# Sparse and block mixers staged among both projections, with shared transposes and one compression for both key groups

## What was changed

Both mixers go through `fused`. The columns of `w_in` are loaded in six chunks by need; the first two are followed by a lead (cells numbered -1), then each attention step is followed by its share of the remaining input cells and of the output cells. In the sparse mixer the selected and window keys are turned once per group into `keys_t`, the queries once per head into a slot of `qk`, and the compression makes 30 rows (both groups) of keys and then of values; the compressed keys are turned afterwards. Norm and rotation of the second four heads move among the attention steps.

```diff
+            "nsa": [[(D, HALF)], [(0, HALF)], [(D + 2 * KVW, KVW), (D + 4 * KVW, KVW)], [(D + 5 * KVW, KVW + 3 * H2)],
+                    [(D + 3 * KVW, KVW)], [(HALF, HALF)]],
+            "moba": [[(0, HALF)], [(D, HALF)], [(2 * D, HALF)], [(HALF, HALF)], [(D + HALF, HALF)],
+                     [(2 * D + HALF, HALF)]],
...
+            "nsa": [("in", 2, BOTH, -1, -1), ("in", 3, BOTH, -1, -1), ("in", 4, BOTH, -1, -1), ("in", 5, BOTH, 0, 8),
+                    ("out", 0, BOTH, 11, 13), ("out", 1, BOTH, 14, 16), ("out", 2, BOTH, 17, 19),
+                    ("out", 3, BOTH, 20, 22), ("out", 4, LOWER, 24, 24), ("out", 5, LOWER, 26, 26)],
+            "moba": [("in", 2, BOTH, -1, -1), ("in", 3, LOWER, -1, -1), ("in", 3, UPPER, 0, 0), ("in", 4, BOTH, 0, 1),
+                     ("in", 5, BOTH, 2, 6), ("out", 0, BOTH, 7, 7), ("out", 1, BOTH, 8, 8), ("out", 2, BOTH, 9, 9),
+                     ("out", 3, BOTH, 10, 10), ("out", 4, LOWER, 11, 11), ("out", 5, LOWER, 11, 11)],
...
@@ plan
...
+                for h, chunks_ in ((0, 3), (4, 6)):
+                    hs[h]["prep"], hs[h]["v_taken"] = True, chunks_
+                return hs
...
                 for h in range(H2):
-                    g = h // HPG
-                    hs.append(dict(q=h * DH2, k=("cmp", g), v=("cmp", g), dh=DH2, mask="cmp", y=h * DH2,
-                                   scale=SCALE2, gate=h, first=True))
-                    for n, br in ((2, 1), (4, 2)):
-                        hs.append(dict(q=h * DH2, k=("proj", D + n * kvw + g * DH2),
-                                       v=("proj", D + (n + 1) * kvw + g * DH2), dh=DH2, mask="causal",
-                                       y=h * DH2, scale=SCALE2, gate=br * H2 + h, first=False))
+                    g, at = h // HPG, len(hs)
+                    common = dict(q=h * DH2, dh=DH2, y=h * DH2, scale=SCALE2, slot=h % 2)
+                    for br in (1, 2):
+                        hs.append(dict(common, k=("keys", (br - 1) * KVG + g), mask="causal",
+                                       v=("proj", D + (2 * br + 1) * KVW + g * DH2), gate=br * H2 + h, first=br == 1))
+                    hs.append(dict(common, k=("cmp", g), v=("cmp", g), mask="cmp", gate=h, first=False))
+                    hs[at]["turn"] = True
+                hs[3 * HPG]["prep"] = True
                 return hs
+
+        def turns(h):
+            return "slot" not in h or "turn" in h
 
@@ TensorE
...
             def turn_qk(h):
                 kd = h.get("kd", h["dh"])
                 tiles = [proj[:, t, h["q"]:h["q"] + kd] for t in range(TT)]
-                if h["k"][0] != "cmp":
+                if h["k"][0] not in ("cmp", "keys"):
                     tiles += [rows_of(h["k"], t, kd) for t in range(TT)]
                 transposes(tiles, c["T"])
                 return c.up("T") - 1
...
                                   skip_group_check=True)
                         continue
                     w = P if h["mask"] and t == 0 else SEQ
-                    last = mm(S[:, t, 0:w], q, qk[0:kd, b, TT * P:TT * P + w], start=(t == 0), stop=True,
-                              skip_group_check=True)
+                    keys = keys_t[:, h["k"][1] // KVG, h["k"][1] % KVG, 0:w] if h["k"][0] == "keys" \
+                        else qk[0:kd, b, TT * P:TT * P + w]
+                    last = mm(S[:, t, 0:w], q, keys, start=(t == 0), stop=True, skip_group_check=True)
                 last.then_inc(s_full, 1)
...
                 if h["k"][0] == "cmp":
-                    tiles = [pr[:, b, t, 0:N_CMP] for t in range(TT)]
+                    tiles = [cmp_pr[:, h["k"][1], b, t, :] for t in range(TT)]
...
                     if h["k"][0] == "cmp":
-                        last = mm(O[:, t, 0:dh], pt[0:N_CMP, b, t * P:(t + 1) * P],
-                                  vc[0:N_CMP, h["v"][1], :], start=True, stop=True, skip_group_check=True)
+                        last = mm(O[:, t, 0:dh], pt[0:KVG * N_CMP, b, t * P:(t + 1) * P],
+                                  cmp_rows[0:KVG * N_CMP, 1, :], start=True, stop=True, skip_group_check=True)
                         continue
...
 
+                def compressed():
+
+                    at = KVG * N_CMP
+                    for s_, dst in ((0, S), (1, O)):
+                        for u in range(4):
+                            m = n + chunk_unit(kind, 4) + CHUNK_UNITS + 4 * s_ + u
+                            pe.wait_ge(unit_full[m % RING], 2 * LOADED * (m // RING + 1))
+                            for h in range(2):
+                                for j in range(4):
+                                    l = 8 * u + 4 * h + j
+                                    last = mm(dst[0:at, 0, 0:DH2], cmp_in[:, s_, l, :, :].rearrange("p g n -> p (g n)"),
+                                              ring[:, m % RING, h, j * P:(j + 1) * P], start=(l == 0), stop=(l == CMP_L - 1))
+                            last.then_inc(unit_used, 1)
+
+                def nsa_lead():
+
+                    dense([cell for cell in lead if cell[1] == 2])
+                    prepared()
+                    for s_ in range(2):
+                        transposes([proj[:, t, D + s_ * KVW + g_ * DH2:D + s_ * KVW + (g_ + 1) * DH2]
+                                    for g_ in range(KVG) for t in range(TT)], c["T"])
+                        c.up("T")
+                    dense([cell for cell in lead if cell[1] > 2])
+                    prepared()
+                    prepared()
+                    if base:
+                        pe.wait_ge(s_taken, base)
+                        pe.wait_ge(o_taken, base)
+                    compressed()
+                    prepared()
+                    for s_ in (2, 4):
+                        transposes([proj[:, t, D + s_ * KVW + g_ * DH2:D + s_ * KVW + (g_ + 1) * DH2]
+                                    for g_ in range(KVG) for t in range(TT)], c["T"])
+                        c.up("T")
+                    prepared()
+                    bank = t_open(c["T"])
+                    nc.tensor.transpose(bank[0:P, 0:KVG * N_CMP], cmp_rows[0:KVG * N_CMP, 0, :],
+                                        ident[0:KVG * N_CMP, 0:KVG * N_CMP]).then_inc(t_full, 1)
+                    copied(c["T"])
+                    c.up("T")
+
+                if kind == "nsa":
+                    nsa_lead()
+                else:
+                    dense(lead)
                 for step in range(n_heads + 4):
                     if step < n_heads:
                         h = heads[step]
...
-            def moba():
-                linear(ACT_PAIR, WIDTH["moba"])
-                prepared()
-                proj_complete()
-                attention(plan("moba"))
-                mixer_out(KT)
-
-            def nsa():
-                kvw = KVG * DH2
-
...
-                linear(ACT_PAIR, NSA_IN, after={2: turn_kv})
-                prepared()
-                proj_complete()
-                n = c["unit"]
-                for s in range(2):
-                    for u in range(4):
-                        m = n + 4 * s + u
-                        pe.wait_ge(unit_full[m % RING], 2 * LOADED * (m // RING + 1))
-                        for h in range(2):
-                            for j in range(4):
-                                l = 8 * u + 4 * h + j
-                                w = ring[:, m % RING, h, j * P:(j + 1) * P]
-                                if s == 0:
-                                    last = mm(S[:, 0, 0:KVG * N_CMP], w,
-                                              cmp_in[:, 0, l, :, :].rearrange("p g n -> p (g n)"),
-                                              start=(l == 0), stop=(l == CMP_L - 1))
-                                else:
-                                    for g in range(KVG):
-                                        last = mm(G[0:N_CMP, g, 0, 0:DH2], cmp_in[:, 1, l, g, :], w,
-                                                  start=(l == 0), stop=(l == CMP_L - 1))
-                        last.then_inc(unit_used, 1)
-                c["unit"] = n + 8
-                prepared()
-                attention(plan("nsa"))
                 mixer_out(KT)
 
@@ VectorE
...
             def moba(s):
-                linear(3 * D, proj, started.pop(s),
-                       {2: lambda: norm_rope("moba", (0, 1)), 4: lambda: norm_rope("moba", (2, 3))}, hook_first=(4,))
-                done()
-                attention(plan("moba"))
-                turn_out(KT)
+                n = c["unit"]
+
+                def lead(take):
+                    ahead(n + 3 * CHUNK_UNITS)
+                    norm_rope("moba", 0)
+                    take(2, 0)
+                    ahead(n + 3 * CHUNK_UNITS + 2)
+                    norm_rope("moba", 1)
+                    done()
+                    ahead(n + 4 * CHUNK_UNITS)
+                    take(2, 1)
+                    take(3, 0)
+
+                def second_q():
```

(129 more changed lines are left out.)

161 lines of the change are left out of this document (79 added, 82 removed).

## What the kernel has to compute

```python
def _nsa_mixer(h, w_in, ...):            # w_in: 1024 x 2584
    q, kc, vc, ks, vs, kw, vw, gates = split(h @ w_in)       # 1024, six times 256, 24
    q, kc, ks, kw = (rope(rms_norm(each head)))
    gates = sigmoid(gates)
    # 15 overlapping blocks of 32 positions, compressed by 32 matrices of 128 x 128
    kc = einsum('bnlgd,lde->bnge', kc[:, cidx] + cmp_pos[0], w_cmp[0])
    vc = einsum('bnlgd,lde->bnge', vc[:, cidx] + cmp_pos[1], w_cmp[1])
    o_c = softmax(q kc^T, finished blocks) vc
    o_s = softmax(q ks^T, causal in the selected blocks) vs   # at 256 positions all are selected
    o_w = softmax(q kw^T, causal, window 512) vw
    return (g0 * o_c + g1 * o_s + g2 * o_w) @ w_out           # w_out: 1024 x 1024

def _moba_mixer(h, w_in, ...):           # w_in: 1024 x 3072
    q, k, v = split(h @ w_in)
    q, k = (rope(rms_norm(each head)))
    return softmax(q k^T, causal) v @ w_out                   # one block holds all 256 positions
```

## The kernel as it stood

| | |
|---|---|
| time, median of 3 runs | 3565.32 us (3556.3 to 3566.18) |
| profiled execution | 3553.03 us, span 3551.3 us |
| TensorE (PE) busy | 3339.0 us, 94% |
| VectorE (DVE) busy | 1992.6 us, 56% |
| ScalarE (ACT) busy | 1644.4 us, 46% |
| chain that ended last | PE 80%, DVE 11%, ACT 3%, DMA 2% |
| sparse mixer | about 2117 to 2333 us of the span |
| block mixer | about 3222 to 3361 us of the span |

### Profiler output for the unedited kernel

One profiled execution on the slowest core, in us unless ns is written; L12 is line 12 of the kernel. 1 busy time (PEld: TensorE's weight loads), 2 busy tenths in 40 slices (PEclk: granted clock), 3 DMA queues, 4 the chain that ended last, 5 costly groups with the idle time before them and its releaser, 6 DMA issues.

```text
span 3551.3 us, 52163 instructions
## 1 busy us (share of the span) xinstructions
PE 3339.0 (94%) x19516; PEld 2890.8 (81%) x19516; DVE 1992.6 (56%) x2832; ACT 1644.4 (46%) x2477; POOL 202.2 (6%) x239
## 2 busy tenths in 40 slices
PE   7998999998999998999998999799969998999899
PEld 6976988976988977988977988688758877887697
DVE  5555556566556555656555655655555555556563
ACT  4444444444444445444443543544444446445553
POOL 1011000000000000001001011000000000001100
PEclk9998999998999999999998998899989999999999
DMA  6553555642655543555552655045514550555254
GB/s 200 188 181 97 183 178 185 193 149 79 190 182 185 187 140 107 172 189 177 187 187 77 196 175 167 13 160 184 178 48 166 187 168 1 168 194 178 78 190 154
DMA packets 399915, 551.98 MB, mean 155 GB/s; under 512 B 34960, under 2 KB 235744, under 8 KB 399744
## 3 DMA queue, kind: packets, MB, share of 16 engines
q1 hardware_dynamic: 395936, 536.10, 46.6%
q0 software_dynamic: 2976, 10.81, 0.9%
q10 hardware_dynamic: 832, 2.74, 0.2%
HBM read 548.47 MB, written 1.05 MB: 155 GB/s over the span
## 4 chain that ended last, share of the span: by engine, by line
PE 80%; DVE 11%; ACT 3%; DMA 2%; issue 1%; SPq 1%; POOL 0%; DVEq 0%; ACTq 0%; POOLq 0%
PE G L720 14%; PE G L724 14%; PE G L721 14%; PE G L812 10%; PE G L814 10%; PE G L813 10%; DVE ring_lo_sb L1696 4%; PE T L696 2%; PE G L1181 1%; PE O L935 1%; PE S L906 1%; ACT ring_hi_sb L1252 1%; DVE act_hi_sb L1710 1%; SPq L507 1%; DVE act_lo_sb L1720 1%
## 5 line engine op out<-in xcount | busy, mean ns | idle before, releaser
L1696 DVE TENSOR_TENSOR ring_lo_sb<-ring_sb,ring_hi_sb 128x1024 fp32r<-128x1024 f32 (+2 forms) x996 | 1203.6, 1224 | 693.8 <-ACT ring_hi_sb L1252 673.6
L1252 ACT ACTIVATE ring_hi_sb<-ring_sb 128x1024 fp32r<-128x1024 f32 (+1 forms) x1028 | 1060.6, 1044 | 858.9 <-DMA ring_sb<-ffn_w_down 222.6
L812 PE MATMUL G<-act_hi_sb,ring_hi_sb 128*128 128x256 f32 x3072 | 861.9, 281 | 2.7 <-DVE ring_lo_sb L1696 2.3
L813 PE MATMUL G<-act_lo_sb,ring_hi_sb 128*128 128x256 f32 x3072 | 856.6, 279 | 0.0
L814 PE MATMUL G<-act_hi_sb,ring_lo_sb 128*128 128x256 f32 x3072 | 856.3, 279 | 0.0
L720 PE MATMUL G<-ring_hi_sb,hid_hi_sb 128*128 128x512 f32 x1456 | 583.4, 401 | 13.9 <-DVE hid_lo_sb L1729 8.1
L812 PEld LDWEIGHTS G<-act_hi_sb,ring_hi_sb 128*128 128x128 f32 x3072 | 576.9, 188 | 6.0 <-DVE ring_lo_sb L1696 5.7
L721 PE MATMUL G<-ring_lo_sb,hid_hi_sb 128*128 128x512 f32 x1456 | 581.0, 399 | 0.0
L814 PEld LDWEIGHTS G<-act_hi_sb,ring_lo_sb 128*128 128x128 f32 x3072 | 577.2, 188 | 0.0
L813 PEld LDWEIGHTS G<-act_lo_sb,ring_hi_sb 128*128 128x128 f32 x3072 | 576.0, 187 | 0.0
L724 PE MATMUL G<-ring_hi_sb,hid_lo_sb 128*128 128x512 f32 x1408 | 559.3, 397 | 0.0
(11 more groups left out here) (230 smaller groups left out, 2560.2 us busy)
## 6 DMA issues: line engine op xcount, KB each, us to landing
ring_sb<-ffn_w_gate_up SPq DMA_DIRECT2D x704, 256.0 KB, 3.9
ring_sb<-ffn_w_down SPq DMA_DIRECT2D x352, 256.0 KB, 3.7
ring_sb<-mlp_w_up SPq DMA_DIRECT2D x256, 256.0 KB, 3.8
ring_sb<-mlp_w_down SPq DMA_DIRECT2D x256, 256.0 KB, 3.6
ring_sb<-a_w_in SPq DMA_DIRECT2D x48, 256.0 KB, 4.2
ring_sb<-sb_w_in SPq DMA_DIRECT2D x48, 256.0 KB, 3.9
ring_sb<-moba_w_in SPq DMA_DIRECT2D x48, 256.0 KB, 3.9
ring_sb<-nsa_w_in SPq DMA_DIRECT2D x40, 256.0 KB, 3.9
```

What stands on the lines that cost most here:

```text
L812: mm(dst, hi, act_hi[:, kt, :], start=(kt == 0 and f == 0), stop=False, skip_group_check=True)
L813: mm(dst, hi, act_lo[:, kt, :], start=False, stop=False, skip_group_check=True)
L1252: fn(ring_hi[:, s_, :, 0:w], ring[:, s_, :, 0:w], ACT.Copy).then_inc(hi_ready, 1)
L1696: v.tensor_tensor(ring_lo[:, s_, :, 0:w], ring[:, s_, :, 0:w], ring_hi[:, s_, :, 0:w], ALU.subtract).then_inc(lo_ready, 1)
```

## Forecast, written ahead of the run

The prediction took TensorE to bound the kernel as a whole, with other engines ending many waits inside the two mixers. Savings of 51 and 18 us, 69 rounded to 70, gave 3565 - 70 = 3495 us, range 3465 to 3530 us.

## Timing with the edit

New time over old: 0.9965, so close to no change.

With the change the kernel takes 3544.66 us (median of 9 runs, 3532.61 to 3551.81), beside 3556.3 us for the kernel before (9 runs, 3545.49 to 3566.18). The ratio is 0.9965, with a 95% interval from 0.9948 to 0.9981: some 12 us less, where 70 had been forecast.

What follows compares the result with a forecast made beforehand.

Steps and rivals of the forecast that it cites:

- The work taken from TensorE: Sparse mixer: shorter compression 14 us less, fewer turned tiles 7 us less, higher clock perhaps 10 us less.
- the price of what the change adds: Ahead of the compression: a serial lead of VectorE work, with VectorE near its limit; no size in the sum.
- The filling of waits by dense cells: Attention's waits: dense cells give back some 20 of 30 idle us in the sparse mixer, 12 of 18 in the block mixer.
- The block mixer's term: Block mixer: some 12 us less idle time and 6 us by the clock, so 18 us less.
- its way to the other side: Both mixers: lead and VectorE queue stall TensorE, 40 us in the lead, some 45 in steps; about 3580 us; slower 0.03.
- the forecast's 69 us: Both mixers: 51 us less in the sparse mixer and 18 us less in the block mixer, rounded to 70.

## Review

### Why the prediction was wrong

The forecast was 70 us less: in the sparse mixer 31 us less work for TensorE (a shorter compression, fewer turned tiles, a higher clock) and 20 of its 30 idle us filled by dense cells, in the block mixer 18 of idle time and clock. Measured were 12 us less for the kernel, 27.0 less for the sparse mixer and 11.0 more for the block mixer.

- The work taken from TensorE came out near its size, in part by luck. Its busy time in the sparse mixer fell from 185.4 to 152.3 us, 33.1 where 31 had been summed (29.4 and 30.5 in two other kernels with the same sparse mixer), and the compression from 29.5 to 14.1 us. But the clock rose in the compression, which ran at 1.00, and not in the attention steps, where dense cells were to lift it: it was 0.90 there before and 0.87 after. And a saving that was in no term came in: the input projection, counted from the start of each product to the start of the next, took 65.5 us of TensorE before and 59.2 after, in part because its clock did not fall in this execution and in part because its last 24 columns no longer make a chunk of their own.
- The step that failed is the price of what the change adds. The forecast named it, a serial lead ahead of the first attention step and a VectorE that must norm, rotate and split as much as before in a shorter stage, and put nothing for it into the sum. It came as long waits: in the attention of the sparse mixer TensorE had no wait over 1.3 us before, and four over 2 us after, 16.9 us together; in the block mixer it had one over 2 us before (5.2), and six after, 22.2 us together.
- The filling of waits by dense cells was sized too high as well. Of the sparse mixer's 30 idle us 20 were to be filled, and nearly 20 of the 30 stood in its attention; there the waits up to 2 us fell from 19.3 to 7.6 us. In the block mixer 12 of 18 were to be filled; without the long waits its idle time fell from 13.2 to 4.8 us. A cell dealt behind an attention step did not run while that step waited: TensorE stood still for 5.54 us up to 2286.48 us, ahead of the last results, and two output cells, whose weights had been used for the first 128 rows before, stood behind these in its program and ran only from 2295.82 us. With the long waits the idle time of the whole sparse mixer rose from 29.4 to 35.5 us.
- The block mixer's term had the wrong sign. Its idle time rose from 18.4 to 27.1 us and its clock fell from 0.95 to 0.91. With only this mixer put back into its phases it took 137.0 us, and the kernel 3535.28 us, where the kernel before took 3556.14.
- The main cause is the norm and rotation of the second four heads, which the change moved among the attention steps; the forecast had the stalls of VectorE's queue only as its way to the other side. Each attention step needs an answer from ScalarE and VectorE within the step, and these two also split the weights. With this arithmetic left out the sparse mixer fell by 10.6 us, the block mixer by 20.5, and the kernel to 3507.23 us, where the kernel before took 3556.14; two of the sparse mixer's long waits went (4.6 and 4.5 us) and three of the block mixer's (12.3 us together). With the first four heads' norms left out too, but for the compressed keys', the block mixer fell by another 9.5 us, the sparse mixer by 1.9, within the noise. With the block mixer in its phases, leaving the second four heads' norms out took 0.6 us, or 4.3 by idle time alone; in the sparse mixer this was not run. The two mixers missed the forecast's 69 us by 53, and the second four heads' norms make up some 31 of these, as far as kernels that leave work out can tell. Before the change the same chains ran beside long chunks of the projection, which need only splits; the change moved them among steps that need ScalarE and VectorE all the time.
- Over the whole stage it is no lack of throughput: VectorE was busy for 65% and ScalarE for 49% of the sparse mixer after the change. But in the stretch of one wait VectorE was nearly full, 6.40 of 7.00 us from 2225 to 2232 us, while ScalarE was busy for 0.99. Elsewhere the engines wait for one another: VectorE idled 7.30 us for a split that stood behind ScalarE's scaling, and TensorE for VectorE. The Trainium skill, "TensorE: Matmul & The Clock Gate", section "Architectural detail: the array is 16× 32×32, not 1× 128×128", states that the queues of ScalarE and VectorE are strictly first in, first out; the trace agrees in these 7.30 us.

What remains open is which arrangement would hide these chains. Spread over more steps and behind the splits, their waits joined into one for the rotation (7.3 and 13.5 us), and the mixers took 190.0 and 146.5 us; with their chunks earlier, 184.3 and 152.0 spread and 183.7 and 156.6 in one piece. No arrangement gave back more than some 4 us in a mixer. In the block mixer that speaks for the amount of work among the steps, though the earlier chunks also took dense cells out of the first steps; in the sparse mixer some 4 us belong to the distance between chunk and head. This rests on what did not help, not on a run that hid the chains. Of the sparse mixer's idle time 23.7 us stay when all but the compressed keys' norms are left out; a part is at the last results, where six splits in a row stand ahead on both ScalarE (5.78 us) and VectorE (6.9 us). Taking four of them from VectorE alone cut that wait from 5.54 to 2.03 us and the mixer's idle time to 30.4 us, but at a lower clock the mixer took 187.5 us as before.

### What to carry to other kernels

Dense work dealt among latency-bound steps fills a wait only if it stands ahead of that wait in TensorE's program; behind it, it waits too, and what it brings along (splits, the norms of its columns) can lengthen the other engines' answers. A cost that a forecast names needs a number in its sum, and not only in the story of how it could fail. Before moving a stage, ask which engines answer every step, and keep chains that cross three engines beside work that needs no answers. When a wait is named, look at what stands ahead on each engine that has the same pattern: with four of six splits taken from VectorE's queue, the same six in ScalarE's kept 2.0 of 5.5 us of the wait.

### What the runs showed of the hardware

A long wait could cost more than its length, as the granted clock fell around it. In the sparse mixer TensorE idled 4.5 us up to 2220.65 us, and by 2222.1 us four score matmuls took 1.62 us, which took 0.82 us at 2209.5. Windows of the kernel after: from 2225 to 2232 us, across the next wait of 4.63 us, the granted clock was 0.50, the level of 1.2 GHz, while the compression had run at 1.00, the level of 2.4 GHz.

```profile
2225.00:2232.00 7.00, 2.37 (x6) 1.82 (x6) 6.40 (x20) 0.99 (x4) 0.00 (x0) 0.50 0.00 0
```

In the block mixer TensorE's busy time made up 8.2 of the 20.5 us that went with the late norms, with the same 554 products at a clock of 0.97 in place of 0.91. A wait is not all that stood ahead of such a fall: in the kernel before the clock was 0.51 from 2190 to 2211 us, in the compression, and TensorE had been busy for all of the 12 us ahead of it. The profile's "issue" can also hide a plain wait: the 4.63 us of idle TensorE that it put there ended 0.1 us after VectorE had finished the tile that the matmul needed.
